# HGRN2 steps placed anew over six slots, decay products of SSD ahead of a wait, bf16 masks, and other FFN weights a slot

## The diff under test

1. The parts of an HGRN2 step get other offsets. On PE: output products 14 to 15, state updates 11 to 12, transposed keys and scores 9 to 10 (ahead of the projection g of the same slot), values 1 to 8 of the same step (seven slots later). On ACT: square 15 to 16, copy of the state history 13 to 14, copy of transposed keys 10 to 11, values 2 to 9. On DVE: output scaling 16 to 17, state chain 12 to 13, mask 10 to 11, the q, k products 8 to 9, the scan of the log decays 5 to 4.
2. `EG` (exponentiated decays) and `QV` (silu of q) get a second buffer each, indexed by T % 2, and the waits that guard them look one step further back.
3. In SSD's tiles the decay products (`DA` against `tri`) go ahead of the wait for the last silu of the convolution.
4. The sample masks are multiplied with a bf16 copy of `seqm` (`SEQB`), and the mask product `BKm` is made in four parts, each with its own semaphore step.
5. The FFN weights of the six HGRN2 slots go from (1.5, 3.0, 0.7, 0.7, 0.7, 1.2) to (1.0, 2.0, 0.7, 1.0, 0.7, 1.0); their sum goes from 7.8 to 6.4, and the other stages' weights stay.

```diff
 SS_A = "x e1 ln s0 s1 r E B ee bt z " + seq("m%d", 16) + " q l e"
-SS_D = "h db a0 a1 a2 a3 a4 a5 a6 a7 da co nc tc cm xd w c xe bm " + seq("p%d q%d", 16) + " y g o"
+SS_D = "h db a0 a1 a2 a3 a4 a5 a6 a7 da co nc tc cm xd w c xe bm0 bm1 bm2 bm3 " + seq("p%d q%d", 16) + " y g o"
 
...
         LBC, HO, NHO, FB, NBG, AROW = [dcol[:, i * 4:i * 4 + 4] for i in range(5)] + [dcol[:, 24:32]]
+        SEQB = dcol[0:64, 32:40].bitcast(BF16)
         DTB = cols[:, C_DTB:C_DTB + 8]
...
         MRS = rf(8704, 512)
-        QV, KV, TH, LF, GG, GS_, EG, EN, RST = [rf(i * 512, 512) for i in range(9)]
+        KV, TH, LF, GG, GS_, EN, RST = [rf(i * 512, 512) for i in range(7)]
+        EG, QV = [rf(3584, 512), rf(9856, 512)], [rf(4096, 512), rf(10368, 512)]
         GT = [rf(4608 + i * 512, 512) for i in range(2)]
...
 
-        iniD, iniA = steps("iniD", "d sst tail ho nho fb bg ar gst"), steps("iniA", "th ar")
+        iniD, iniA = steps("iniD", "d sst tail ho nho fb bg ar sb gst"), steps("iniA", "th ar")
         ffG, ffU, ffS, ffM, ffO = [steps("ff" + k, "m") for k in "GUSMO"]
...
                 e.wait_ge(ld_k, 16 * 2)
+                e.tensor_copy(out=SEQB, in_=seqm).then_inc(iniD.at(0, "sb"), 1)
+                e.wait_ge(*iniD.v(0, "sb"))
                 for _ in range(6):
...
                     e.matmul(PC0, lhsT=ones[:, :], rhs=SQ, start=True, stop=True).then_inc(hlP.at(o + T, "sq"), 1)
-                T = hg_due(k, 14)
+                T = hg_due(k, 15)
                 if T is not None:
...
                     m.then_inc(hcP.at(o + T, "o"), 1)
-                T = hg_due(k, 11)
+                T = hg_due(k, 12)
                 if T is not None:
...
                     e.wait_ge(*hcD.v(o + T, "sm"))
-                    if even_head(T):
-                        e.wait_ge(*hvA.v(hg_v(hf, T), "v1"))
                     hv = (T // 2 % 2) * 128
...
                 if T is not None:
-                    if T < 7:
-                        e.wait_ge(*hfA.v(o + T + 1, "q"))
-                    else:
-                        e.wait_ge(*hcA.v(o + T - 1, "g"))
-                    proj(e, ("g", hf, T // 2), hf, (T % 2) * 512, 512, PJ).then_inc(hcP.at(o + T, "g"), 1)
-                T = hg_due(k, 9)
-                if T is not None:
                     e.wait_ge(*hcD.v(o + T, "ke"))
...
                         e.wait_ge(*hcD.v(o + T - 1, "s7"))
-                    if even_head(T + 1):
-                        e.wait_ge(*hvA.v(hg_v(hf, T + 1), "v1"))
+                    if even_head(T):
+                        e.wait_ge(*hvA.v(hg_v(hf, T), "v1"))
                     for ti in range(4):
...
                     m.then_inc(hcP.at(o + T, "sc"), 1)
-                T = hg_due(k, 2)
-                if T is not None:
-                    e.wait_ge(*hfA.v(o + T, "th"))
-                    proj(e, ("q", hf, T // 2), hf, (T % 2) * 512, 512, PJ).then_inc(hfP.at(o + T, "q"), 1)
-                T = hg_due(k, 1)
+                T = hg_due(k, 10)
+                if T is not None:
+                    if T < 7:
+                        e.wait_ge(*hfA.v(o + T + 1, "q"))
+                    else:
+                        e.wait_ge(*hcA.v(o + T - 1, "g"))
+                    proj(e, ("g", hf, T // 2), hf, (T % 2) * 512, 512, PJ).then_inc(hcP.at(o + T, "g"), 1)
+                T = hg_due(k, 8)
                 if even_head(T):
-                    if T >= 2:
-                        e.wait_ge(*hcD.v(o + T - 2, "s7"))
-                    elif T == 1:
-                        e.wait_ge(*hvA.v(hg_v(hf, 0), "v1"))
+                    if T > 0:
+                        e.wait_ge(*hcD.v(o + T - 1, "s7"))
                     wv(e, ("v", hf, T // 4))
...
                     vproj(e, hf, (T % 2) * 512 + 256, PC2).then_inc(hvP.at(hg_v(hf, T), "v1"), 1)
+                T = hg_due(k, 2)
+                if T is not None:
+                    e.wait_ge(*hfA.v(o + T, "th"))
+                    proj(e, ("q", hf, T // 2), hf, (T % 2) * 512, 512, PJ).then_inc(hfP.at(o + T, "q"), 1)
                 T = hg_due(k, 0)
...
             for k in range(HG_SLOTS):
-                T = hg_due(k, 15)
+                T = hg_due(k, 14)
+                if T is not None:
+                    e.wait_ge(*hcD.v(o + T, "s6"))
+                    if T > 0:
+                        e.wait_ge(*hcP.v(o + T - 1, "o"))
+                    e.activation(out=SBF[:, 1:8, :], in_=HIST, func=AF.Copy).then_inc(hoA.at(o + T, "hc"), 1)
+                T = hg_due(k, 16)
                 if T is not None:
...
                     e.activation(out=SQ, in_=PC0, func=AF.Square).then_inc(hoA.at(o + T, "sq"), 1)
-                T = hg_due(k, 13)
-                if T is not None:
-                    e.wait_ge(*hcD.v(o + T, "s6"))
-                    if T > 0:
-                        e.wait_ge(*hcP.v(o + T - 1, "o"))
-                    e.activation(out=SBF[:, 1:8, :], in_=HIST, func=AF.Copy).then_inc(hoA.at(o + T, "hc"), 1)
                 T = hg_due(k, 1)
...
                     if T > 0:
-                        e.wait_ge(*hcD.v(o + T - 1, "s7"))
-                    e.activation(out=EG, in_=GG, func=AF.Exp).then_inc(hcA.at(o + T, "eg"), 1)
+                        e.wait_ge(*hcD.v(o + T - 1, "ke"))
+                    e.activation(out=EG[T % 2], in_=GG, func=AF.Exp).then_inc(hcA.at(o + T, "eg"), 1)
                     e.activation(out=EN, in_=GG, func=AF.Exp, scale=-1.0).then_inc(hcA.at(o + T, "en"), 1)
...
                     e.activation(out=RST, in_=RST, func=AF.Exp, scale=-0.5).then_inc(hlA.at(o + T, "e"), 1)
+                T = hg_due(k, 11)
+                if T is not None:
+                    e.wait_ge(*hcP.v(o + T, "kt"))
+                    if T > 0:
+                        e.wait_ge(*hcP.v(o + T - 1, "u1"))
+                    e.activation(out=KEt, in_=PC1b[:, 0:512], func=AF.Copy).then_inc(hcA.at(o + T, "kt"), 1)
                 T = hg_due(k, 11)
...
                     e.activation(out=GT[T % 2], in_=PJ, func=AF.Silu).then_inc(hcA.at(o + T, "g"), 1)
-                T = hg_due(k, 10)
-                if T is not None:
-                    e.wait_ge(*hcP.v(o + T, "kt"))
-                    if T > 0:
-                        e.wait_ge(*hcP.v(o + T - 1, "u1"))
-                    e.activation(out=KEt, in_=PC1b[:, 0:512], func=AF.Copy).then_inc(hcA.at(o + T, "kt"), 1)
-                T = hg_due(k, 3)
-                if T is not None:
-                    e.wait_ge(*hfP.v(o + T, "q"))
-                    if T > 0:
-                        e.wait_ge(*hcD.v(o + T - 1, "qd"))
-                    e.activation(out=QV, in_=PJ, func=AF.Silu).then_inc(hfA.at(o + T, "q"), 1)
-                T = hg_due(k, 2)
+                T = hg_due(k, 9)
                 if even_head(T):
...
                         e.activation(out=VT[:, T % 2, 2 * j:2 * j + 2, :], in_=(PC1, PC2)[j].rearrange("p (t v) -> p t v", t=2), func=AF.Copy).then_inc(hvA.at(iv, "v%d" % j), 1)
+                T = hg_due(k, 3)
+                if T is not None:
+                    e.wait_ge(*hfP.v(o + T, "q"))
+                    if T >= 2:
+                        e.wait_ge(*hcD.v(o + T - 2, "qd"))
+                    e.activation(out=QV[T % 2], in_=PJ, func=AF.Silu).then_inc(hfA.at(o + T, "q"), 1)
                 yield
...
                     e.tensor_tensor(out=OAT[:, T // 2, (T % 2) * 512:(T % 2) * 512 + 512], in0=GT[T % 2], in1=RST, op=ALU.mult).then_inc(hoD.at(o + T, "oa"), 1)
-                T = hg_due(k, 16)
+                T = hg_due(k, 17)
                 if T is not None:
...
                     e.scalar_tensor_tensor(out=GT[T % 2], in0=PC0, scalar=cols[:, C_HN:C_HN + 1], op0=ALU.mult, in1=GT[T % 2], op1=ALU.mult).then_inc(hoD.at(o + T, "on"), 1)
-                T = hg_due(k, 12)
+                T = hg_due(k, 13)
                 if T is not None:
...
                         e.scalar_tensor_tensor(out=SST[:, hc, :] if u == 7 else HIST[:, u, :], in0=SST[:, hc, :] if u == 0 else HIST[:, u - 1, :],
-                                               scalar=EG[:, u * 64 + 63:u * 64 + 64], op0=ALU.mult,
+                                               scalar=EG[T % 2][:, u * 64 + 63:u * 64 + 64], op0=ALU.mult,
                                                in1=(PC1, PC2)[u % 2][:, (u // 2) * 128:(u // 2) * 128 + 128], op1=ALU.add).then_inc(hcD.at(o + T, "s%d" % u), 1)
-                T = hg_due(k, 10)
+                T = hg_due(k, 11)
                 if T is not None:
...
                                     in1=maskP.unsqueeze(1).to_broadcast([128, 4, 128]), op=ALU.mult).then_inc(hcD.at(o + T, "sm"), 1)
-                T = hg_due(k, 8)
+                T = hg_due(k, 9)
                 if T is not None:
...
                         e.wait_ge(*hcP.v(o + T - 2, "o"))
-                    e.tensor_tensor(out=QD[T % 2], in0=QV, in1=EG, op=ALU.mult).then_inc(hcD.at(o + T, "qd"), 1)
```

(38 more changed lines are left out.)

## What the kernel has to compute

```python
# every layer: x += 1/2 SwiGLU(rms(x)); x += Mixer(rms(x)); x += 1/2 SwiGLU(rms(x))
# layer 0 mixer: HGRN2 (4 heads of 128) and Mamba-2 SSD (8 heads of 64, state 128), one input and one output projection
# layer 1 mixer: GLA (4 heads, key 128, value 256)
def swiglu(x, w_in, w_out):                       # D_MODEL 1024, D_FF 2816
    gate, up = jnp.split(x @ w_in, 2, axis=-1)
    return (jax.nn.silu(gate) * up) @ w_out

def chunked_gated_linear_attention(q, k, v, log_f, s0):          # chunks of 64 tokens
    ...
    g = jnp.cumsum(gc, axis=2)
    g_last = g[:, :, -1:]
    q_dec = qc * jnp.exp(g)
    k_inv = kc * jnp.exp(-g)
    k_end = kc * jnp.exp(g_last - g)
    scores = jnp.where(causal, jnp.einsum('bnihk,bnjhk->bnhij', q_dec, k_inv), 0.0)
    o_intra = jnp.einsum('bnhij,bnjhv->bnihv', scores, vc)
    def step(s, inp):
        q_d, k_e, v_c, decay = inp
        o_inter = jnp.einsum('bihk,bhkv->bihv', q_d, s)
        s = decay[..., None] * s + jnp.einsum('bjhk,bjhv->bhkv', k_e, v_c)
        return s, o_inter
    ...

def chunked_ssd(x, dt, a, b, c, s0):
    ...
    cum = jnp.cumsum(dtc * a.astype(f32).reshape(G, R), axis=2)
    decay = jnp.exp(jnp.where(causal, cum[:, :, :, None] - cum[:, :, None, :], -jnp.inf))
    ...

def hgrn2_mixer(q_raw, f_raw, i_raw, g_raw, lb, state, norm_w):
    f = lb + (1.0 - lb) * jax.nn.sigmoid(f_raw.astype(jnp.float32))
    q = jax.nn.silu(q_raw)
    o, s_new = chunked_gated_linear_attention(heads(q), heads(1.0 - f), heads(i_raw), heads(jnp.log(f)), state)
    o = rmsnorm(o, norm_w).reshape(B, L, HGRN_WIDTH) * jax.nn.silu(g_raw.astype(jnp.float32))
    return o.astype(q_raw.dtype), s_new

def trunk(x, s_hgrn, s_ssm, s_conv, s_gla, p):   # run twice: prompts (8 x 2048 tokens, zero states), samples (128 x 4, given states)
    ...
```

## The kernel as it stood

| | before |
|---|---|
| time, median of 3 runs (lowest to highest) | 3181.59 us (3166.63 to 3522.37) |
| the profiled execution: time, span | 3160.28 us, 3158.7 us |
| spans of the 8 cores in it | 3141.1 to 3158.7 us |
| TensorE (PE) matmul busy | 2740.7 us, 87% |
| VectorE (DVE), ScalarE (ACT), GpSimd (POOL) busy | 1256.1 us (40%), 1097.0 us (35%), 293.4 us (9%) |
| share of the chain that ended last | PE 69%, DVE 10%, ACT 6%, issue 6%, DMA 5% |
| PE busy in 80 us from 240, 320, 400, 480, 560, 640, 720 us | 75.2, 64.2, 60.7, 58.4, 61.9, 57.6, 50.2 us |

### Its profile

One profiled execution on the slowest core, in us unless ns is written; L12 is line 12 of the kernel. 1 busy time (PEld: TensorE's weight loads), 2 busy tenths in 40 slices (PEclk: granted clock), 3 DMA queues, 4 the chain that ended last, 5 costly groups with the idle time before them and its releaser, 6 DMA issues.

```text
span 3158.7 us, 46772 instructions; the slowest of 8 cores (3141.1 to 3158.7 us)
## 1 busy us (share of the span) xinstructions
PE 2740.7 (87%) x16471; PEld 1487.4 (47%) x16471; DVE 1256.1 (40%) x2283; ACT 1097.0 (35%) x1862; POOL 293.4 (9%) x524
## 2 busy tenths in 40 slices
PE   5999786776578999999899999998779898998997
PEld 2655443443224655555655444443334465554443
DVE  2233444553345344454434344342423434435223
ACT  3122544454222344443433334342122243442112
POOL 1000000111100000111101000001011000000000
PEclk9999998888779999999999999999989999999999
DMA  9445523335666443525358444346658533355642
GB/s 201 76 67 122 110 38 54 47 58 112 163 178 183 101 69 60 89 46 87 51 83 219 106 68 68 65 66 129 164 130 213 141 63 60 59 114 148 142 74 76
DMA packets 112560, 323.68 MB, mean 102 GB/s; under 512 B 13888, under 2 KB 20432, under 8 KB 109264
## 3 DMA queue, kind: packets, MB, share of 16 engines
q0 software_dynamic: 72464, 194.15, 37.8%
q1 hardware_dynamic: 39872, 126.56, 11.6%
HBM read 453.49 MB, written 61.29 MB: 163 GB/s over the span
## 4 chain that ended last, share of the span: by engine, by line
PE 69%; DVE 10%; issue 6%; ACT 6%; DMA 5%; SPq 1%; DVEq 0%; POOL 0%; ACTq 0%; POOLq 0%
PE ps L494 33%; PE ps L507 17%; PE ps L690 7%; PE ps L798 4%; PE ps L704 3%; DMA Wm<-abc 1%; DVE R L1081 1%; DVE HB L586 1%; ACT L536 1%; DMA Wv<-glv 1%; DVE HA L586 1%; DVE R L1394 1%; DVE HB L765 1%; PE ps L1205 1%; DMA Wi<-fwi 1%
## 5 line engine op out<-in xcount | busy, mean ns | idle before, releaser
L494 PE MATMUL ps<-HA,Wi 128*128 128x384 bf16 (+1 forms) x4224 | 686.3, 322 | 46.3 <-ACT sg L536 23.9
L566 DVE TENSOR_TENSOR aT<-sg,ps 128x384 bf16<-128x384 f32 (+2 forms) x440 | 259.1, 593 | 1166.5 <-PE ps L494 846.3
L507 PE MATMUL ps<-aT,Wu 128*128 128x384 bf16 (+2 forms) x3520 | 676.0, 350 | 2.4 <-ACT sg L536 2.3
L494 PE MATMUL ps<-HB,Wi 128*128 128x512 bf16 x2816 | 650.2, 389 | 18.7 <-ACT FRS L550 8.8
L536 ACT ACTIVATE sg<-ps 128x384 f32<-128x384 f32 (+2 forms) x440 | 227.6, 522 | 980.6 <-PE ps L494 947.8
L494 PEld LDWEIGHTS ps<-HA,Wi 128*128 128x128 bf16 x4224 | 414.7, 99 | 304.2 <-issue 73.9
L507 PEld LDWEIGHTS ps<-aT,Wu 128*128 128x128 bf16 x3520 | 346.3, 100 | 303.9 <-issue 39.6
L494 PEld LDWEIGHTS ps<-HB,Wi 128*128 128x128 bf16 x2816 | 277.2, 100 | 365.0 <-issue 64.8
L577 DVE SCALAR_TENSOR_TENSOR X<-ps,X 128x512 f32<-128x512 f32 (+2 forms) x320 | 189.5, 596 | 507.3 <-PE ps L507 506.8
L625 POOL DMA_DIRECT2D Wi<-fwi x176 | 93.2, 530 | 1567.7 <-PE ps L494 1521.8
L690 PE MATMUL ps<-HA,Wm 128*128 128x512 bf16 x640 | 155.7, 396 | 5.3 <-ACT R L1275 4.7
(11 more groups left out here) (336 smaller groups left out, 2377.1 us busy)
## 6 DMA issues: line engine op xcount, KB each, us to landing
Wi<-fwi POOLq DMA_DIRECT2D x176, 512.0 KB, 5.3
Wu<-fwo POOLq DMA_DIRECT2D x128, 352.0 KB, 4.7
Wm<-abc POOLq DMA_DIRECT2D x96, 256.0 KB, 6.2
Wm<-glc POOLq DMA_DIRECT2D x48, 256.0 KB, 6.2
xd<-X SPq DMA_DIRECT2D x16, 544.0 KB, 4.6
R<-xd SPq DMA_DIRECT2D x16, 544.0 KB, 12.1
xd<-R SPq DMA_DIRECT2D x16, 544.0 KB, 11.9
X<-xd SPq DMA_DIRECT2D x16, 544.0 KB, 11.2
```

The costliest lines, as they stand in the source:

```text
L494: m = e.matmul(PS[G % 4][:, 0:n], lhsT=Wi[i % NWI][:, k, c, :], rhs=H[hf][:, c, t0:t0 + n], start=(c == 0), stop=(c == 7))
L507: m = e.matmul(PS[G % 4][:, 0:n], lhsT=Wu[i % NWO][:, jl, :], rhs=aT[:, jl, t0:t0 + n], start=(jl == 0), stop=(jl == 10))
L566: e.tensor_tensor(out=aT[:, jl, t0:t0 + n], in0=sg[p % 2][:, 0:n], in1=PS[(g_in(fs, g, jl, t) + 1) % 4][:, 0:n], op=ALU.mult).then_inc(ffM ...
```

## Expected

TensorE was taken to bound the program unevenly, with the mixer's own chains setting the pace in the first window. The terms 24 + 7 + 5 + 1 + 4 = 41 us gave 3141 us, range 3095 to 3180 us.

## Timing with the edit

Change in run time: -1.6%.

The changed kernel takes 3119.53 us (median of 4 runs, 3115.95 to 3128.57) against 3174.52 us before. The ratio is 0.9844, 95% interval 0.9827 to 0.986, which is 49 us less. (Some medians, those of before among them, hold executions in which part of the chip ran at a lower granted clock; the ratios leave those out, so I read ratios throughout.)

The account below looks back on a forecast made before the run.

Parts of the forecast that it names:

- HGRN2's waits: PE's waits at the keys' transposes (28.7 us) and output products (18.6 us): about half of 47.3 us goes, 24 us.
- Decay products ahead of the conv wait: In SSD, eight small matmuls each time fill under a third of 23.4 us in 4 waits: 7 us in all.
- Mask product in four parts: In the sample stages, splitting the mask product removes most of the 7.9 us wait: about 5 us.
- the bf16 mask: In the sample mask products, it halves neither with certainty (4410 ns once, 2278 ns four times): 1 us counted.
- The lower FFN weights: Some three FFN units move from HGRN2 into SSD and the sample stages, also short of PE work: about 4 us.
- nearly all in the first window: The 41 us gain falls nearly all where one FFN runs beside a longer mixer chain; little in half B's window.
- The way to the slower side: In HGRN2, the state chain shares the Exp block's slot; each of 16 steps grows 3 to 4 us, ending near 3235 us.

## Review

### Why the prediction was right, and where a step was not

The prediction was 3141 us, 41 us less than the time before, within 3095 to 3180 us. Measured were 3119.53 us and a ratio of 0.9844, 49 us less. The total was right, in part by luck. Of its five terms two were of about the right size, one of them with the wrong cause behind it, one was far too small, one brought nothing, and one was not measured alone.

**The main cause of the outcome.** ACT runs in order, and in HGRN2 its copy of the state history stood ahead of the block of Tanh, Ln and Exp and waited for the state chain on DVE, 8 times and 42.7 us in half A. Everything behind it (the block, the FFN's silu, the q and k products, the keys' transposes on PE) was held with it. With this one copy moved behind the block and nothing else, the kernel took 0.9924 of the time before, 24 us off, 20.0 us of them in HGRN2 of half A. The full set of new places, at the old FFN weights, took 29.2 us off that stage. The rest of the 49 us comes from the decay products ahead of a wait (about 11 us) and from FFN weights and further places, whose gains do not add. The Trainium skill, "Perfetto Trace Analysis", section "Sequencer Loop", says that a sequencer reads its next instruction, and that the instruction then waits for its semaphores. The trace agrees: 4.88 us of idle ACT at the copy, with the Tanh behind it starting only after.

**HGRN2's waits: half of 47.3 us, 24 us.** The size was good (HGRN2 of half A is shorter by 29.2 us at equal weights and by 17.2 us with the new ones), the reasons were not. I named one slot more between the key parts, an Exp that no longer waits for the state chain, and a slot of their own for the values. The last is a misreading: the values had a slot modulo six to themselves on PE before, and now share one with projection q. In the trace of before that Exp started right behind the Ln ahead of it, without a wait, since the copy in front had waited for the chain already; with the copy moved away it waited, but only 4.6 us in 3 steps. The copy alone, at unchanged distances, gave 20.0 of the 29.2 us. PE's list of waits shows only the last link, transposes that wait for a DVE product. The first link stands in ACT's list, and I left it out of the sum.

**Decay products ahead of the conv wait: 7 us.** With the wait put back alone about 11 us of the gain were gone (0.988 for 0.9844), with wide intervals. The forecast is some two thirds of that, and the mechanism is as said: products run while PE would wait. On core 1 in half A the wait for the silu falls from 17.2 to 6.5 us, and 5.0 us come back as a wait for another instruction.

**Mask product in four parts, 5 us, and the bf16 mask, 1 us.** No run took the split alone, so its 5 us stay open. The 7.9 us wait is gone, but with the old weights the same matmul still waits 3.7 us on core 1, now for another DVE product, and the sample parts are shorter by only 1.6 us (181.9 for 183.5 us). By the ratios, decay products and masks together are worth some 16 us and the decay products 11 us, which would leave about 5 us, within wide intervals. The bf16 mask gave nothing: 2279 ns for 2278 ns. The Trainium skill, "VectorE: DVE Perf Modes", section "What auto-detection actually checks", asks for 16-bit tensors with step one in every operand for the doubled rate. The trace agrees: the mask is 16-bit now, but it is still broadcast along the innermost dimension, with step zero, and the time stayed. No run gave the mask another step.

**The lower FFN weights: 4 us, in the first window.** This is the step that failed. Put alone into the kernel before, they gave 15.5 us (0.9951); in the profiled execution, 11.1 us of the 13.6 us won up to the end of the second window were won inside it, where I had said that there is little to win because PE is busy for 76.14 of 80 us. I had counted the three FFN units that move in half A and not the 11 that leave HGRN2 of half B. HGRN2 got 25.3 us shorter there, SSD behind it took 10 of them and grew by only 12.1 us. PE's idle time fell in both stages (27.9 to 24.8 us and 23.6 to 19.6 us), which is some 7 of the 11 us; the rest I can't assign. In the first window, where I had expected the gain, HGRN2 and SSD won 22.6 us. The sample parts gave 16.3 us back, where PE was busy for 12.9 us more with FFN matmuls moved there and idle for no less, and only 2.5 us were left at the window's end. In the changed kernel, though, no gain of the weights can be measured: without them it took 0.9834 of the time before, with them 0.9844.

**The sum, "nearly all in the first window".** The sum came out because its errors cancel, and that is luck. The terms do not add: HGRN2's part is worth about 36 us at the old weights (if the others add to the weights) and 18 us at the new ones. Of the gain the first window has 23.6 us and the second 21.7 us.

**The way to the slower side.** I said the state chain would fall in the slot of the Exp block, and that each step would grow by 3 to 4 us. The collision is real: with one buffer for decays and q each, at the old weights, HGRN2 of half B grew by 18.5 us, 2.3 us a step, that of half A by 4.4 us, and the kernel went from 0.9834 to 0.9889 of the time before. The second buffers are what keeps it away; I had not set them against it. Even so it would not have made the change slower: without them the kernel with the new places and old weights was 35 us faster than before, with them 53 us.

### What to carry to other kernels

When PE waits for a product late in a chain, follow the chain back over the waits of the other engines, and look for the first engine that stands still with independent work queued behind the wait; moving that one waiting instruction behind the block can be worth more than any new distance. Weights that share filler work between stages and places that remove waits may draw on the same idle time, as their gains here did not add, so measure each with the other fixed. Filler work moved into a stage that waits is free only if it falls into the waits: look at the idle time of that stage, before and after. A second buffer that no wait in one stage asks for may be what another stage, with more work woven in, depends on.

### What the runs showed of the hardware that was not expected

DVE's product of a 64x2048 bf16 tile with a broadcast mask takes 2278 ns with an f32 mask and 2279 ns with a bf16 one. Split in four, 4096 elements take 4 times 1206 ns, 4.8 us, for 4410 ns in one, from which I estimate about 140 ns for each further instruction. The granted clock was higher where fewer waits were left: in HGRN2 of half A on core 1 it was 0.89 before, with PE busy for 147.96 of 202 us, 0.91 with the full change, with 141.49 of 184 us, and 0.94 with the new places and the old weights, with 142.60 of 172 us. That last stretch holds 23 matmul records more than the first and 5.4 us less busy time, so part of what a removed wait gave here came as faster matmuls.
